# A two-layer decoder trunk with eight experts: loops of four experts for loops of two, down units with two neighbouring rows a partition, another feeding order

**Trace summary.** How to read it: one execution, slowest core, us unless ns; L and a number is a source line. 1 busy time by engine, 2 the same in 40 slices (tenths; PEclk the granted TensorE clock), 3 DMA queues, 4 the chain that set the end, 5 groups by cost and what they waited for, 6 DMA issues and landing times.

```text
span 1429.6 us, 19371 instructions
## 1 busy us (share of the span) xinstructions
PE 1390.6 (97%) x7119; PEld 1173.2 (82%) x7119; DVE 1113.0 (78%) x919; ACT 971.8 (68%) x1218; POOL 33.7 (2%) x61
## 2 busy tenths in 40 slices
PE   7999999999998999999999999999999999999997
PEld 6886899998877888888878888878888888888785
DVE  5765454454848789889879888987988898898797
ACT  5574453344556677778767787877877787787684
POOL 2000200000001000000000000000000000000200
PEclk9999999999998999999999999999999999999999
DMA  9351875554614999999999999999999999999993
GB/s 329 120 177 60 315 260 189 176 187 165 162 60 143 389 382 367 380 400 375 369 366 374 369 379 397 369 381 376 370 372 391 387 370 378 398 369 381 400 386 142
DMA packets 148873, 441.73 MB, mean 309 GB/s; under 512 B 7376, under 2 KB 36128, under 8 KB 148800
## 3 DMA queue, kind: packets, MB, share of 16 engines
q1 hardware_dynamic: 143744, 423.19, 80.1%
q0 software_dynamic: 4672, 16.42, 3.0%
q10 hardware_dynamic: 384, 1.07, 0.2%
HBM read 425.45 MB, written 15.20 MB: 308 GB/s over the span
## 4 chain that ended last, share of the span: by engine, by line
PE 91%; DVE 4%; DMA 2%; issue 1%; ACT 1%; SPq 0%; ACTq 0%; DVEq 0%
PE bank L527 28%; PE bank L529 28%; PE bank L528 28%; PE bank L1012 2%; DVE weights_lo L1569 1%; DMA weights_raw<-in_exp_w_gate_up 1%; PE bank L650 1%; DVE weights_lo L2075 1%; DMA weights_raw<-in_exp_w_down 0%; ACT weights_hi L1149 0%; PE bank L1054 0%; PE bank L549 0%; PE bank L641 0%; DMA gain_rows<-in_ffn_norm 0%; DMA weights_raw<-in_w_out 0%
## 5 line engine op out<-in xcount | busy, mean ns | idle before, releaser
L1149 ACT ACTIVATE weights_hi<-weights_raw 128x1024 fp32r<-128x1024 f32 x794 | 792.9, 1054 | 294.0 <-DMA weights_raw<-in_exp_w_gate_up 178.7
L2075 DVE TENSOR_TENSOR weights_lo<-weights_raw,weights_hi 128x2048 fp32r<-128x2048 f32 x328 | 744.7, 2290 | 107.6 <-ACT weights_hi L1149 106.0
L527 PE MATMUL bank<-weights_hi,hT_hi 128*128 128x512 f32 (+2 forms) x1024 | 400.9, 391 | 10.3 <-issue 3.9
L529 PE MATMUL bank<-weights_lo,hT_hi 128*128 128x512 f32 (+2 forms) x1024 | 397.1, 388 | 0.0
L528 PE MATMUL bank<-weights_hi,hT_lo 128*128 128x512 f32 (+2 forms) x1024 | 396.8, 388 | 0.0
L527 PE MATMUL bank<-weights_hi,mT_hi 128*128 128x512 f32 (+1 forms) x616 | 240.3, 390 | 3.8 <-DVE weights_lo L1569 1.4
L528 PE MATMUL bank<-weights_hi,mT_lo 128*128 128x512 f32 (+1 forms) x616 | 238.2, 387 | 0.0
L529 PE MATMUL bank<-weights_lo,mT_hi 128*128 128x512 f32 (+1 forms) x616 | 238.2, 387 | 0.0
L527 PEld LDWEIGHTS bank<-weights_hi,hT_hi 128*128 128x128 f32 x1024 | 193.3, 189 | 52.0 <-issue 7.8
L529 PEld LDWEIGHTS bank<-weights_lo,hT_hi 128*128 128x128 f32 x1024 | 193.1, 189 | 39.4
L528 PEld LDWEIGHTS bank<-weights_hi,hT_lo 128*128 128x128 f32 x1024 | 193.3, 189 | 37.8
(11 more groups left out here) (302 smaller groups left out, 785.8 us busy)
## 6 DMA issues: line engine op xcount, KB each, us to landing
weights_raw<-in_exp_w_gate_up SPq DMA_DIRECT2D x224, 1024.0 KB, 6.1
weights_raw<-in_exp_w_down SPq DMA_DIRECT2D x112, 1024.0 KB, 6.4
weights_raw<-in_ffn_w_gate_up SPq DMA_DIRECT2D x22, 1024.0 KB, 5.1
weights_raw<-in_ffn_w_down SPq DMA_DIRECT2D x11, 1024.0 KB, 4.9
weights_raw<-in_w_in_a SPq DMA_DIRECT2D x8, 1024.0 KB, 8.9
slots<-zeros POOLq DMA_DIRECT2D x16, 512.0 KB, 11.7
weights_raw<-in_w_in_b SPq DMA_DIRECT2D x6, 1024.0 KB, 5.0
weights_raw<-in_w_out SPq DMA_DIRECT2D x5, 1024.0 KB, 4.9
```

Of the source, the lines that this page charges most:

```text
L527: mm(psum, st[0], mv[0], start=first, stop=False)
L529: return mm(psum, st[0], mv[1], start=False, stop=last)
L1149: A(whi[n % RING][:, half], raw[n % RING][:, half], ACT.Copy).then_inc(weights_hi, 1)
L2075: V.tensor_tensor(wlo[n % RING][:], raw[n % RING][:], whi[n % RING][:].bitcast(F32), SUB).then_inc(weights_lo, 1)
```

**Starting point.**

- median of three runs: 1433.69 us (1431.46 to 1436.09)
- profiled execution, its own time: 1431.27 us
- its span: 1429.6 us
- TensorE busy: 1390.6 us, 97% of the span
- weight loads of TensorE: 1173.2 us, 82%
- VectorE busy: 1113.0 us, 78%
- ScalarE busy: 971.8 us, 68%
- granted TensorE clock: 0.994 of full speed
- DMA: 441.73 MB, mean 309 GB/s
- chain that ended last: TensorE 91%, VectorE 4%, DMA 2%, issue 1%, ScalarE 1%

**Computes.**

```python
def moe_swiglu(h, router_w, exp_w_gate_up, exp_w_down):
    logits = (h @ router_w).astype(jnp.float32)
    top_v, top_i = lax.top_k(logits, TOP_K)            # 2 of 8
    gates = jax.nn.softmax(top_v, axis=-1)
    combine = jnp.sum(jax.nn.one_hot(top_i, N_EXPERTS, dtype=jnp.float32) * gates[..., None], axis=-2)
    y = jnp.zeros(h.shape, jnp.float32)
    for e in range(N_EXPERTS):                         # gate_up (1024, 7168), down (3584, 1024) each
        y = y + combine[..., e:e + 1] * swiglu(h, exp_w_gate_up[e], exp_w_down[e], D_FF_EXPERT)
    return y.astype(h.dtype)
```

**Change tried.**

- TensorE, ScalarE and VectorE loop over four experts at a time and run the last four outside the loop. The round's offset for the last ones is counted from `NE - 4`.
- A down unit holds, in partition p, rows 2p and 2p + 1 of its 256 rows, in place of rows p and 128 + p. So a partition's 8 KB are contiguous in HBM. The transposes of the activated block take every second column in turn, to match.
- In the second mixer one of the five splits ahead of the output's end is done earlier, on ScalarE ahead of the first group's high part, on VectorE ahead of its low part.
- In the last expert ScalarE and VectorE handle the last turned block between the last two splits, and in every expert VectorE makes the narrow step's product after two of four splits and not after all four.

```diff
@@ sync
-            down = exp_w_down[0].rearrange("e (u k p) c -> e u p k c", k=2, p=P)
+            down = exp_w_down[0].rearrange("e (u p k) c -> e u p k c", k=2, p=P)
@@ tensor, expert_turn
                     for i in range(4):
-                        ins = tr(bank[TURN_BANKS[h]][:, i * P:(i + 1) * P],
-                                 e_act[:, h * 512 + i * P:h * 512 + (i + 1) * P], ident[:])
+                        c = h * 512 + i // 2 * 256 + i % 2
+                        ins = tr(bank[TURN_BANKS[h]][:, i * P:(i + 1) * P], e_act[:, c:c + 255:2], ident[:])
@@ tensor (scalar and vector the same)
-            pairs = pe.snap(rounds * (NE // 2) - 1)
-            with pe.Fori(0, pairs) as pair:
-                for par in range(2):
-                    expert(pe.snap(pair * 2 + par), par, False)
-            final = pe.value_load(rounds_i[0:1, 1:2], min_val=NE - 2, max_val=ROUNDS * NE - 2)
-            expert(final, 0, False)
-            expert(pe.snap(final + 1), 1, True)
+            fours = pe.snap(rounds * (NE // 4) - 1)
+            with pe.Fori(0, fours) as four:
+                for i in range(4):
+                    expert(pe.snap(four * 4 + i), i % 2, False)
+            final = pe.value_load(rounds_i[0:1, 1:2], min_val=NE - 4, max_val=ROUNDS * NE - 4)
+            for i in range(4):
+                expert(pe.snap(final + i), i % 2, i == 3)
@@ scalar, second mixer
             group_probs(2)
+            feed(1)
             rows_hi(0)
...
-            feed(5)
+            feed(4)
@@ scalar, expert
                 if last:
-                    splits(n + 8, 2, m)
+                    splits(n + 8, 1, m)
+                    down_hi(turns + 7, False)
+                    splits(n + 9, 1, m)
                     act.wait_ge(pick_turned, 1)
                     A(pickT[:], bank[GATE_BANKS[1]][:, 0:TOK], ACT.Copy).then_inc(pickT_ready, 1)
-                    down_hi(turns + 7, False)
@@ vector, router
-            V.tensor_scalar(rounds_i[:, 1:2], route[0:1, 39:40], float(NE - 2), None, ADD).then_inc(routed, 1)
+            V.tensor_scalar(rounds_i[:, 1:2], route[0:1, 39:40], float(NE - 4), None, ADD).then_inc(routed, 1)
@@ vector, expert
                 down_lo(turns + 5, True)
-                splits(n + 4, 4, m)
+                splits(n + 4, 2, m)
                 activate(used + (n + 4), done + 4, False)
+                splits(n + 6, 2, m)
                 if last:
-                    splits(n + 8, 2, m)
+                    splits(n + 8, 1, m)
                     down_lo(turns + 7, False)
+                    splits(n + 9, 1, m)
```

More of the change, by code:

```diff
@@ L1531, in _ @@
             rounds = act.value_load(rounds_i[0:1, 0:1], min_val=1, max_val=ROUNDS)
[L1532 to L1538, removed]
+            fours = act.snap(rounds * (NE // 4) - 1)
+            with act.Fori(0, fours) as four:
+                for i in range(4):
+                    expert(act.snap(four * 4 + i), i % 2, False)
+            final = act.value_load(rounds_i[0:1, 1:2], min_val=NE - 4, max_val=ROUNDS * NE - 4)
+            for i in range(4):
+                expert(act.snap(final + i), i % 2, i == 3)
             nc.scalar.preload_act_table(ACT.Sqrt)
@@ L2141, in _ @@
             rounds = dve.value_load(rounds_i[0:1, 0:1], min_val=1, max_val=ROUNDS)
[L2142 to L2148, removed]
+            fours = dve.snap(rounds * (NE // 4) - 1)
+            with dve.Fori(0, fours) as four:
+                for i in range(4):
+                    expert(dve.snap(four * 4 + i), i % 2, False)
+            final = dve.value_load(rounds_i[0:1, 1:2], min_val=NE - 4, max_val=ROUNDS * NE - 4)
+            for i in range(4):
+                expert(dve.snap(final + i), i % 2, i == 3)
             dve.wait_ge(x_final, 4)
```

**Outcome.** New time over old: 0.9945, so faster.

| | before | after |
|---|---|---|
| median of six runs | 1433.76 us (1431.46 to 1436.64) | 1425.42 us (1422.66 to 1426.93) |
| ratio, with its 95% interval | | 0.9945 (0.9928 to 0.9962) |
| profiled execution, its own time | 1431.27 us | 1426.67 us |
| span | 1429.6 us | 1424.5 us |

The account below looks back on a forecast made before the run. The prediction took the expert stage to be bound by TensorE. Its terms, 6.43 + 0.7 + 1.3 = 8.4 us, took 1433.7 to 1425.3 us, within 1420 to 1430.

Parts of the forecast that it names:

- The two returns cost 3.85 and 2.58 us and all 6.43 come back: Expert stage: TensorE's branches back to its loop head cost 3.85 and 2.58 us; without them 6.43 us are saved.
- The last expert gives 0.7 us: End of the chain: stands of 0.91 us (narrow turn) and 1.24 us (last down units) shrink, 0.7 us for both.
- VectorE's earlier product: Last expert: the product made earlier should remove TensorE's 0.91 us stand before the narrow turn, within the 0.7 us.
- the last unit would take over as what TensorE waits for: Last expert: the 1.24 us stand goes only in part, since the last unit must still land and be split twice.
- The earlier split in the second mixer gives 1.3 us: Second mixer: TensorE's 1.38 us stand for the first split of the remaining output units shrinks, saving 1.3 us.
- The down rows give nothing and cost nothing: Down loads: longer reads win nothing or little, as TensorE isn't waiting for them in a middle expert.
- a rival of 12 us: Expert turns: stride-two reads make turns half as long again, adding about 12 us, to about 1437; slower given 0.05.

**Why the prediction was right, and where it missed.**

Measured: 1425.4 us, forecast 1425.3, range 1420 to 1430. **The main cause of the gain is that TensorE no longer returns to the head of its loop.** Before, it returned twice and stood 1.93 and 2.01 us with no work and nothing that released it, and the first stand was followed by 5 us at a granted clock of 0.66. With TensorE's loop alone changed, ScalarE and VectorE still returning, the distance between the third turns of two experts over the first return fell from 122.18 to 118.33 us, the stretch over all experts from 837.4 to 832.3 us, and the kernel took 0.9976 (0.9963 to 0.9989) of the time before. With all three loops changed and nothing else it took 0.9967 (0.9953 to 0.998), that is 4.7 us less. The second cause is the earlier split in the second mixer: the stretch there is 1.6 us shorter in each of the four profiles that have it than in the four without. The feeding orders alone measured 0.9990 (0.9976 to 1.0005), which is not clear of noise.

In the change's trace the experts gave 3.8 us where 6.4 were forecast, the second mixer 1.6 for 1.3 and the end 1.2 for 0.7, together 6.6 for 8.4; the two timings of the change say 7.9 and 8.9 by their ratios. So the total of 8.4 hit closer than its terms, and closer than these measurements can tell, which is in part luck:

- *The two returns cost 3.85 and 2.58 us and all 6.43 come back.* The mechanism was right: the two stands went when TensorE's loop went. The size was too large. One reading of one execution was taken for the constant: in two other kernels with loops of two the same returns were 2.0 and 3.7, and 2.0 and 2.3 us long, so the six average 2.7 and a pair 5.5; the two long ones are those behind which the granted clock fell to 0.66 over 5 us. And part is given back: with the returns gone, TensorE stood 0.35 to 1.41 us at a late load in a middle expert, a stand that the three profiles with loops of two don't have. Loops alone gave 4.7 us by the timing and 3.8 by the trace: of the 6.4, 1.6 were lost at two middle experts and 1.0 ahead of the last expert's third turn, where the forecast had left 2.0 us of stands for late weights (0.60 and 1.44) out of its account. In the change's trace the 6.4 lost 1.2 at expert 6 and 1.6 to the slower transposes.
- *The last expert gives 0.7 us.* This fits the mean of several profiles, but its reason is not borne out. VectorE's earlier product was to remove a stand of 0.91 us before the narrow turn; that stand is in the profile before alone, and three kernels with the old feeding order don't have it. The stretch behind the last expert's third turn fell by 1.2 us in the change's trace (41.73 to 40.53) and by 1.6 with the feeding orders alone, but the means of four profiles with the old order and four with the new differ by 0.6. That the last unit would take over as what TensorE waits for was right: 1.10 us, on its low part.
- *The earlier split in the second mixer gives 1.3 us.* The stand of 1.38 us went, and the stretch there fell by 1.63 us, from 22.43 to 20.80; right in mechanism, slightly small.
- *The down rows give nothing and cost nothing.* The second half missed. The strided transposes were put at the far end only, as a rival of 12 us, should a turn take half as long again. Their weight loads did, 209 ns for 140, but the transposes hardly, 283 for 272: eight take 0.95 us for 0.87, an expert 118.56 for 118.33, some 1.8 us over eight experts; alone the change measured 1.0013 (0.9999 to 1.0027).

By the timings of single parts the sum would be 4.2 us and not 8; the whole was measured twice, 0.9945 (0.9928 to 0.9962) and 0.9938 (0.9923 to 0.9954), so the total stands, and what isn't settled is whether the parts help one another. Removing the down rows from the whole change didn't make it faster (0.9944 against 0.9938), though alone they were 1.9 us slower, not clear of noise. That longer reads relieve the loads once TensorE runs without a break would explain it; this was only argued, and TensorE's waits for weights in the last three experts don't show it (3.3 and 3.8 us with the rows, 3.8 without).

**What to carry to other kernels.**

Where a tensor engine runs without a gap, look at the distance between the same landmark in successive loop bodies: a longer one exactly where the program branches back prices the return, and a body so long that no return is left takes it away. Take that price from several executions, since a stand of 2 us may or may not bring a slower clock behind it. Do the same with any stand: one of 0.91 us was here in one profile and not in three others with the same order of work. And when the last idle time of one engine is removed, look for short new stands behind its loads before counting the whole gain. That the loads lose the pauses in which they caught up fits the traces (a DMA share of 0.54 over the 5 us behind the first return before, 1.03 over the same window without it), but was not tested by itself.

**What the runs showed of the hardware.**

- A return of TensorE to the head of its loop cost 2.0 to 3.9 us with 1.7 to 2.0 us of it idle; leaving the loop by falling through cost nothing that could be read (118.33 us between experts there, as in straight code). ScalarE and VectorE return as well, and with TensorE's loop alone changed it stood at neither place.
- Of six such stands two were followed by a granted clock of 0.66 over 5 us: one of 1.93 us, and one of 1.77 in the kernel with the down rows alone. Behind one of 2.01 us, in the same execution as the first, the clock stayed at 1.00.
- Transposes whose input is read with a stride of two float32 had a median of 283 ns against 272, and their weight loads 209 against 140. The Trainium skill ("SBUF — State Buffer", "Door 1: The DMA port swizzle") states that float32 may be strided by up to four elements without loss; here the measurement shows a loss, most of it in the weight load, and it decides.
- A down load of 1 MB issued between 600 and 1300 us took at most 9.7 to 10.0 us in the three profiles with returns, and at most 10.3 to 11.3 in the five without; the median in the kernel with the 11.3 was 6.5.
